# The first loads of an encoder layer in another order, and x shifted and scaled straight from PSUM

## The edit

The order of the first loads changes from modulation 0, 1, input 0, x first half, modulation 2, 3, x second half, input 2, to modulation 0, 1, 2, 3, x first half, input 0, x second half, input 2. The rest of the order stays. For tiles 0 to 3 of x, the copies from PSUM to SBUF go, and `uT_high` and `uT_low` read PSUM. The first input piece is split in two halves, woven between the tiles of u. On TensorE, the first x tiles come after the scale-and-shift products, and the second x tiles before tile 3 of the first units, and no longer after tile 0.

```diff
-    order = [("early", 0), ("early", 1), ("win", 0), ("early", 2), ("early", 3), ("win", 2),
+    order = [("early", 0), ("early", 1), ("early", 2), ("early", 3), ("win", 0), ("win", 2),
              ("early", 4), ("early", 5), ("win", 1), ("early", 6), ("early", 7)]
-X_AT = (3, 5)
+X_AT = (4, 5)
...
 # ScalarE
-                act.activation(uT_split[0][:, t, :], uT[:, t, :], ACT.Identity,
+                act.activation(uT_split[0][:, t, :], ps[:, 4 + t, :] if t < 4 else uT[:, t, :], ACT.Identity,
...
-            win_high(0)
-            xT_out(0)
-            xT_out(2)
-            for t in range(4):
-                uT_high(t)
+            uT_high(0)
+            win_high(0, (slice(0, PIECE // 2),))
+            uT_high(1)
+            win_high(0, (slice(PIECE // 2, PIECE),))
+            uT_high(2)
+            uT_high(3)
             win_high(2)
...
 # TensorE
             early_column(0, 0)
-            x_tiles(0)
             early_share(2)
             early_share(3)
             early_column(0, 1)
+            x_tiles(0)
...
-            wait_piece(0)
             for t in range(4):
+                pe.wait_ge(S["win_low_made"], t // 2 + 1)
                 pe.wait_ge(S["uT_split_done"], t + 1)
+                if t == 3:
+                    x_tiles(1)
                 for u in range(4):
                     ins = unit_tile(u, t)
-                if t == 0:
-                    x_tiles(1)
...
 # VectorE
-                step(dve.tensor_scalar(whole, uT[:, t, :], modc[:, SC_A * KT + t:SC_A * KT + t + 1],
-                                       modc[:, SH_A * KT + t:SH_A * KT + t + 1], ALU.mult, ALU.add))
-                dve.wait_ge(S["uT_high"], t + 1)
+                if t < 4:
+                    dve.wait_ge(S["uT_high"], t + 1)
+                    dve.tensor_scalar(whole, ps[:, 4 + t, :], modc[:, SC_A * KT + t:SC_A * KT + t + 1],
+                                      modc[:, SH_A * KT + t:SH_A * KT + t + 1], ALU.mult, ALU.add
+                                      ).then_inc(S["xT_dve"], 1)
+                    dve.wait_ge(S["xT_dve"], t + 1)
...
-            early_piece(0)
-            early_piece(1)
+            for n in range(4):
+                early_piece(n)
...
-            win_low(0)
-            early_piece(2)
-            xT_out(1)
-            xT_out(3)
-            early_piece(3)
             early_modc(0)
             dve.wait_ge(S["consts"], 1)
-            dve.wait_ge(S["xT_act"], 2)
-            for t in range(4):
-                uT_low(t)
+            uT_low(0)
+            win_low(0, 0)
+            uT_low(1)
+            win_low(0, 1)
+            uT_low(2)
+            uT_low(3)
             win_low(2)
```

More of the change, by code:

```diff
@@ L101, with parts_made @@
 FRONT_USES = [len(FRONT[s::RAW_SLOTS]) for s in range(RAW_SLOTS)]
-X_AT = (3, 5)
+X_AT = (4, 5)
 WIN_ORDER = [0, 2, 1] + list(range(3, WIN_PIECES))
+def parts_made(m):
+    return WIN_ORDER.index(m) + 2
 EARLY_SEGMENTS = (SC_A, SH_A)
@@ L387, in front_all_freed @@
             engine.wait_ge(S["mod_used"], 24)
-            engine.wait_ge(S["win_low_made"], WIN_PIECES)
+            engine.wait_ge(S["win_low_made"], WIN_PIECES + 1)
         def load_rows(engine, rows):
@@ L409, in _ @@
                     if old_kind == "win":
-                        sp_.wait_ge(S["win_low_made"], WIN_ORDER.index(old) + 1)
+                        sp_.wait_ge(S["win_low_made"], parts_made(old))
                     else:
@@ L729, in _, with win_high @@
                            ).then_inc(S["cond_exp"], 1)
-            def win_high(m):
+            def win_high(m, cols_of=(slice(0, PIECE),)):
                 n = FRONT_AT["win", m]
@@ L738, in win_high @@
                     act.wait_ge(*((S["first_half_used"], g + 1) if m % 2 == 0 else (S["unit_done"], 4 * g + 4)))
-                act.activation(split_piece(m % SPLIT_SLOTS, 0), raw_piece(n % RAW_SLOTS), ACT.Copy
-                               ).then_inc(S["front_split_h"], 1)
+                for cs in cols_of:
+                    act.activation(split_piece(m % SPLIT_SLOTS, 0)[:, cs], raw_piece(n % RAW_SLOTS)[:, cs], ACT.Copy
+                                   ).then_inc(S["front_split_h"], 1)
             def xT_out(t):
@@ L749, in uT_high @@
                     act.wait_ge(S["early_ready"], t // 4 + 1)
-                    act.wait_ge(S["xT_act"], 6 if t else 2)
-                    act.wait_ge(S["xT_dve"], 2)
-                act.activation(uT_split[0][:, t, :], uT[:, t, :], ACT.Identity,
+                if t < 4:
+                    act.wait_ge(S["xT_up"], t + 1)
+                elif t == 4:
+                    act.wait_ge(S["xT_act"], 4)
+                act.activation(uT_split[0][:, t, :], ps[:, 4 + t, :] if t < 4 else uT[:, t, :], ACT.Identity,
                                scale=modc[:, SC_A * KT + t:SC_A * KT + t + 1],
                                bias=modc[:, SH_A * KT + t:SH_A * KT + t + 1]).then_inc(S["uT_high"], 1)
-            win_high(0)
-            xT_out(0)
-            xT_out(2)
-            for t in range(4):
-                uT_high(t)
+            uT_high(0)
[4 more added lines that the diff above has]
+            uT_high(3)
             win_high(2)
@@ L999, in x_tiles @@
                 if half:
-                    pe.wait_ge(S["xT_act"], 2)
-                    pe.wait_ge(S["xT_dve"], 2)
+                    pe.wait_ge(S["xT_dve"], 4)
                 for t in range(4 * half, 4 * half + 4):
@@ L1082, in wait_piece @@
             def wait_piece(m):
-                pe.wait_ge(S["win_low_made"], WIN_ORDER.index(m) + 1)
-            wait_piece(0)
+                pe.wait_ge(S["win_low_made"], parts_made(m))
             for t in range(4):
+                pe.wait_ge(S["win_low_made"], t // 2 + 1)
                 pe.wait_ge(S["uT_split_done"], t + 1)
+                if t == 3:
+                    x_tiles(1)
                 for u in range(4):
                     ins = unit_tile(u, t)
-                if t == 0:
-                    x_tiles(1)
             ins.then_inc(S["first_half_used"], 1)
             wait_piece(2)
-            pe.wait_ge(S["xT_act"], 6)
+            pe.wait_ge(S["xT_act"], 4)
             for u in (4, 5, 6):
@@ L1506, in mod_piece, with win_low @@
                 dve.nop().then_inc(S["mod_used"], 1)
-            def win_low(m):
+            def win_low(m, part=None):
                 slot = FRONT_AT["win", m] % RAW_SLOTS
-                dve.wait_ge(S["front_split_h"], WIN_ORDER.index(m) + 1)
-                dve.tensor_tensor(split_piece(m % SPLIT_SLOTS, 1), raw_piece(slot),
-                                  as_f32(split_piece(m % SPLIT_SLOTS, 0)), ALU.subtract
+                dve.wait_ge(S["front_split_h"], parts_made(m) if part is None else part + 1)
+                cs = slice(0, PIECE) if part is None else slice(part * PIECE // 2, (part + 1) * PIECE // 2)
+                dve.tensor_tensor(split_piece(m % SPLIT_SLOTS, 1)[:, cs], raw_piece(slot)[:, cs],
+                                  as_f32(split_piece(m % SPLIT_SLOTS, 0))[:, cs], ALU.subtract
                                   ).then_inc(S["win_low_made"], 1)
-            def xT_out(t):
-                dve.wait_ge(S["xT_up"], t + 1)
-                dve.tensor_copy(uT[:, t, :], ps[:, 4 + t % 4, :]).then_inc(S["xT_dve"], 1)
             def early_modc(half):
@@ L1535, in uT_low @@
                 whole = tiles(region(M, "RE"))[:, t, :]
-                step(dve.tensor_scalar(whole, uT[:, t, :], modc[:, SC_A * KT + t:SC_A * KT + t + 1],
-                                       modc[:, SH_A * KT + t:SH_A * KT + t + 1], ALU.mult, ALU.add))
-                dve.wait_ge(S["uT_high"], t + 1)
+                if t < 4:
+                    dve.wait_ge(S["uT_high"], t + 1)
[3 more added lines that the diff above has]
+                    dve.wait_ge(S["xT_dve"], t + 1)
+                else:
+                    step(dve.tensor_scalar(whole, uT[:, t, :], modc[:, SC_A * KT + t:SC_A * KT + t + 1],
+                                           modc[:, SH_A * KT + t:SH_A * KT + t + 1], ALU.mult, ALU.add))
+                    dve.wait_ge(S["uT_high"], t + 1)
                 dve.tensor_tensor(uT_split[1][:, t, :], whole, as_f32(uT_split[0][:, t, :]), ALU.subtract
@@ L1571, in _ @@
             early_modc(1)
-            dve.wait_ge(S["xT_act"], 6)
+            dve.wait_ge(S["xT_act"], 4)
             for t in range(4, KT):
```

## The computation

```python
cond = silu(c)
mod = cond @ w_mod + b_mod                        # 1024 x 6144 weights
sh_a, sc_a, g_a, sh_f, sc_f, g_f = split(mod, 6)
u = x * (1.0 + sc_a) + sh_a                       # x: 512 tokens x 1024
y = hybrid_mixer(u, w_in, ...)                    # proj = u @ w_in (1024 x 3592), attention, w_out
x = layer_norm(alpha * x + (1.0 + g_a) * y, ...)
# then a mixture of 16 experts, top 2 for each token, and a second layer_norm
```

## Baseline

| what | before |
|---|---|
| median of 3 runs | 1021.28 us (1021.06 to 1023.68) |
| profiled execution, its own time | 1021.9 us |
| span in the profile | 1020.2 us |
| mean granted TensorE clock | 0.979 |
| busy: PE, DVE, ACT, POOL | 96%, 84%, 57%, 14% |
| chain that ended last, by engine | PE 88%, DVE 7%, DMA 2% |
| DMA, mean over the span | 310 GB/s |
| matmuls of the products, 128x512 | 391 ns mean of one |

### Profiler output for the unedited kernel

The page is one execution under the profiler, slowest core; times in us unless marked ns, Lnnn a source line. Parts: engine busy times, 40 slices in busy tenths (PEclk is TensorE's granted clock), DMA queues, the critical chain, the costliest instruction groups (busy, mean ns, idle before and its releaser), DMA issues.

```text
span 1020.2 us, 13082 instructions
## 1 busy us (share of the span) xinstructions
PE 978.8 (96%) x4572; PEld 791.1 (78%) x4580; DVE 855.5 (84%) x785; ACT 582.9 (57%) x487; POOL 138.7 (14%) x166
## 2 busy tenths in 40 slices
PE   4999999999999998899999999999999999999986
PEld 4778888777777865788888888888888888888862
DVE  5898748388883558899999999989999999998987
ACT  1343221267771142677777777777777777777720
POOL 3012200221223522010011000000000000000030
PEclk9899999999999969999999999999999999999999
DMA  9999934745536156999999999999999999999942
GB/s 330 342 364 411 411 123 115 271 132 166 154 104 220 52 175 219 351 389 391 389 411 380 392 378 401 379 391 380 400 393 390 387 401 392 390 378 412 365 158 110
DMA packets 93822, 316.21 MB, mean 310 GB/s; under 512 B 7392, under 2 KB 7488, under 8 KB 93792
## 3 DMA queue, kind: packets, MB, share of 16 engines
q1 hardware_dynamic: 82720, 280.54, 73.5%
q0 software_dynamic: 7520, 26.33, 7.0%
q10 hardware_dynamic: 3552, 8.96, 2.2%
HBM read 290.08 MB, written 25.72 MB: 310 GB/s over the span
## 4 chain that ended last, share of the span: by engine, by line
PE 88%; DVE 7%; DMA 2%; issue 1%; ACT 1%; POOL 0%; SPq 0%; DVEq 0%; POOLq 0%; ACTq 0%
PE ps L1054 72%; PE ps L1387 3%; DMA RAW_f<-in_w_mod_dram 1%; PE ps L1239 1%; PE ps L1196 1%; PE ps L1327 1%; PE ps L1173 1%; PE ps L1068 1%; PE ps L1226 1%; PE ps L1184 1%; PE ps L1448 1%; PE ps L1206 1%; PE ps L1038 1%; PE ps L1224 1%; DMA RAW_f<-expert_rows,dest 1%
## 5 line engine op out<-in xcount | busy, mean ns | idle before, releaser
L1054 PE MATMUL ps<-SPLIT_f32r,RE_f32r 128*128 128x512 f32 x2576 | 610.8, 391 | 3.8 <-DVE RE_f32r L1939 3.8
L1054 PEld LDWEIGHTS ps<-SPLIT_f32r,RE_f32r 128*128 128x128 f32 x2576 | 482.0, 188 | 104.1 <-issue 3.6
L1915 DVE TENSOR_TENSOR SPLIT_f32r<-RAW_f,SPLIT_f32r 128x2048 fp32r<-128x2048 f32 x204 | 462.9, 2288 | 38.5 <-ACT SPLIT_f32r L918 35.4
L918 ACT ACTIVATE SPLIT_f32r<-RAW_f 128x2048 fp32r<-128x2048 f32 x204 | 391.3, 1920 | 153.6 <-PE ps L1054 153.6
L1054 PE MATMUL ps<-RA_f32r,SPLIT_f32r 128*128 128x512 f32 x320 | 101.8, 396 | 2.1 <-DVE RE_f32r L1539 2.1
L680 POOL COPY row_now<-row_idx 128x1 int32 (+1 forms) x17 | 12.5, 735 | 471.8 <-PE ps L1387 471.8
L1054 PEld LDWEIGHTS ps<-RA_f32r,SPLIT_f32r 128*128 128x128 f32 x320 | 61.0, 191 | 15.0 <-issue 2.1
L1054 PE MATMUL ps<-RE_f32r,SPLIT_f32r 128*128 128x512 f32 x160 | 63.0, 394 | 0.0
L1512 DVE TENSOR_TENSOR SPLIT_f32r<-RAW_f,SPLIT_f32r 128x2048 fp32r<-128x2048 f32 x14 | 32.1, 2290 | 21.4 <-ACT SPLIT_f32r L739 20.7
L947 ACT ACTIVATE RE_f32r<-ps 128x1024 fp32r<-128x1024 f32 x35 | 35.5, 1015 | 22.0 <-PE ps L1387 22.0
L739 ACT ACTIVATE SPLIT_f32r<-RAW_f 128x2048 fp32r<-128x2048 f32 x14 | 26.6, 1910 | 33.6 <-PE ps L1054 17.1
(11 more groups left out here) (270 smaller groups left out, 951.3 us busy)
## 6 DMA issues: line engine op xcount, KB each, us to landing
RAW_f<-in_w_gate_dram SPq DMA_DIRECT2D x68, 1024.0 KB, 7.4
RAW_f<-in_w_up_dram SPq DMA_DIRECT2D x68, 1024.0 KB, 7.7
RAW_f<-in_w_down_dram SPq DMA_DIRECT2D x68, 1024.0 KB, 7.2
RAW_f<-in_w_mod_dram SPq DMA_DIRECT2D x24, 1024.0 KB, 11.1
RAW_f<-in_w_in_dram SPq DMA_DIRECT2D x14, 1024.0 KB, 10.5
RQ_f32r<-qk_rows SPq DMA_DIRECT2D x40, 256.0 KB, 4.1
expert_rows<-RA_f ACTq DMA_DIRECT2D x17, 512.0 KB, 7.1
qk_rows<-RQ_f32r POOLq DMA_DIRECT2D x32, 256.0 KB, 6.5
```

Source lines behind the costliest of these rows:

```text
L918: act.activation(split_piece(n0 % SPLIT_SLOTS, 0), raw_piece(n0 % RAW_SLOTS), ACT.Copy).then_inc(S["split_h"], 1)
L1054: ins = pe.matmul(out, lhs[a], rhs[b], start=first and n == 0, stop=last and n == 2)
L1915: dve.tensor_tensor(split_piece(n0 % SPLIT_SLOTS, 1), raw_piece(n0 % RAW_SLOTS), as_f32(split_piece(n0 % SPLIT_SLOTS, 0)), ALU.subtract).t ...
```

## Measured

The edit hardly moved the run time (-0.48%).

| what | before | after |
|---|---|---|
| first timing, medians (5 and 5 runs) | 1022.25 us | 1017.13 us |
| ratio, 95% interval | | 0.9952 (0.9937 to 0.9968) |
| second timing, medians (14 and 10 runs) | 1020.77 us | 1018.09 us |
| ratio, 95% interval | | 0.9976 (0.9966 to 0.9985) |
| span of the profiled execution | 1020.2 us | 1017.3 us |

The kernel became faster. The two intervals meet between 0.9966 and 0.9968; the second timing has more runs and gives 2.4 us (1.5 to 3.5, the ratio times 1020.8), and the two profiled spans differ by 2.9 us. A pair of single executions is no measure of the size: the profile taken with the second timing spans 1015.0 us, 5.2 less than before.

The account below looks back on a forecast made before the run. It took the way to the first product to bound the kernel, as TensorE heads the chain without a gap from 28.08 us. A start 3.8 us earlier, carried through, gave 1021.3 less 3.8, 1017.5 us, range 1015.5 to 1020.5.

Parts of the forecast that it names:

- Modulation two loads sooner: In the first loads: the fourth modulation piece lands at about 15.6 us, not 21.05; scale and shift are ready at about 20.3.
- What now stands behind it: Before the first product: a quarter of 3.41 us transposes, ScalarE 0.8, VectorE 1.4, half of 2.28; start at 24.3 us.
- The lead at the second columns: On TensorE: it reaches the columns of the second modulation pieces at about 44.6 us, 3.8 before the old 48.39.
- VectorE's list just keeps up: On VectorE: second modulation pieces end at 44.0 us, two earlier than 46.1, so TensorE at about 44.6 just doesn't wait.
- Nothing behind eats the lead: After the second columns: no TensorE wait shows that a shift would meet, so 3.8 us come off 1021.3.
- The way to the slower side: First products: TensorE, fed tile by tile, stays slow three more tiles, losing 6.6 us, about 1024 us; chance of slower 0.09.

## Looking back

### Why the prediction was right, and where its sizes were off

The main cause of the measured outcome: the third and fourth modulation pieces are summed before the input piece, so scale and shift of the first four x tiles are ready at 20.3 us and not at 26.3, the first product of the input projection starts at 24.79 us and not at 28.08, and TensorE, which hardly waits in the input projection, carries 3.07 us of that to the forget gate and still to 188 us. The repeated timing gives 2.4 us (1.5 to 3.5) for the whole kernel. With the old order of loads put back alone, the kernel took 1022.29 us beside 1020.58 before (ratio 1.0017, 1.0008 to 1.0026), so the gain hangs on that order. With the order alone and no engine's list changed, it took 6.6 us more than before (ratio 1.0065), because VectorE waited 9.07 us in its old order for the input piece. The order of loads and the order of the lists are one change.

Step by step:

- **Modulation two loads sooner: right.** The prediction had the fourth modulation piece at 15.6 us and scale and shift at 20.3; the profile has 15.73 and 20.3.
- **What now stands behind it: too short by half a us.** It forecast the first product at 24.3 us, with a quarter of the transposes, a tile on ScalarE, a tile on VectorE and half an input piece ahead of it; it came at 24.79. Those four terms are 4.2 us, and put behind its own 20.3 they give 24.5, so 0.2 us was lost in the adding. The transposes did not have to wait for scale and shift, which gave 0.26 us back. From the start of the transposes at 20.04 us, the chain holds 0.97 us for the first tile, 0.79 on ScalarE, 0.82 and 0.69 on VectorE and 1.15 for the half piece, 4.42 us in all, and another 0.33 us passes between the engines. That is 0.56 us above the four terms: 0.33 for these gaps, which its sum did not have, 0.12 for the transposes and 0.11 for VectorE, whose first operation takes 0.82 us from PSUM where the same one took 0.55 from SBUF.
- **The lead at the second columns: 3.06 us, not 3.8.** This is the term that was mis-sized. Besides the late start (3.29 us ahead, not 3.8), 0.2 us went to one more product at the slow pace: from the first product to the columns it is 20.54 us, and was 20.31. A lead of 3.06 us on the old median gives 1018.2 us.
- **VectorE's list just keeps up: true, but with less room than it sounds.** It forecast the second modulation sums to end at 44.0 us and TensorE to be there at 44.6; they came at 44.8 and 45.33. VectorE's lead there was 1.3 us, where two were forecast. In another execution, whose products did not start slowly, TensorE did wait, 0.94 and 0.44 us, and gained only 0.45 us over the first profile at the forget gate. So VectorE, 1.3 us earlier than before at its two low parts, limits what a still earlier first product could bring.
- **Nothing behind eats the lead: right to 188 us, not settled after it.** It is 3.07 us at the forget gate and at 188 us. Further on two single executions can't tell: the same difference is 3.5 us at 391 us, 2.3 at 963 and 2.9 in the spans, and 5.2 in the spans with the repeated execution.
- **The way to the slower side did not open.** It was that the products, fed tile by tile, would stay slow for three more tiles. Starts of products lay 0.43 us apart until 29.19 us and 0.23 us after; in the kernel before, the change of pace came at about 32 us. In these two executions either kernel started with some ten slow products, all in the first tile's twelve.

The forecast time, 1017.5 us, was the old median, 1021.28, less 3.8. It met the first 1017.13 us closely partly by luck: that timing gave 5.1 us between its medians, the repetition 2.7 (1020.77 to 1018.09). The likeliest outcome was put at faster by over 0.3%; the first timing has that (0.48%), the repetition, with more runs, has 0.24%, with 0.3% still in its interval (0.15% to 0.34%). So the direction and the way are shown, and the size by the repetition, 1.5 to 3.5 us, is below the 3.8 forecast.

The copies left out are a small part of the gain, and the halves of the first input piece a larger one. With the copies to SBUF put back the second columns came 0.12 us later and the ratio to before was 0.9976, the same as that of the changed kernel. With the first input piece whole, in a single execution, the first product came 1.23 us later and the columns 0.65; what that is worth in time is open. The later places of the two groups of x transposes were not tried alone.

### What to carry to other kernels

When the first product waits for several loads, try first the one with the longest chain of work behind it, and change every engine's list with the load queue: with the queue alone changed this kernel lost 6.6 us, with the lists and the rest of the change but not the queue 1.7, with both it won 2.4 in the timing with more runs. Count the hand-overs between engines in the sum, since here they took 0.33 us of a chain of 4.75. A lead at the start is worth only what the next engine's list can follow, so read that list's own advance (here 1.3 us) before paying for more.

### What the runs showed of the hardware

The granted clock in the profile seems to have missed a slow stretch. These are windows (start and end, length, busy us and instructions of PE, PEld, DVE, ACT and POOL, then the granted clock, DMA share, GB/s) of the kernel before:
```profile
30.00:32.00 2.00, 2.00 (x6) 1.57 (x5) 1.97 (x4) 1.06 (x1) 0.00 (x0) 0.50 1.06 388
33.00:35.00 2.00, 2.00 (x19) 1.96 (x17) 1.93 (x4) 1.51 (x4) 0.00 (x0) 1.00 1.05 385
```
of the changed kernel:
```profile
20.00:28.00 8.00, 6.76 (x25) 5.74 (x25) 6.14 (x9) 6.10 (x7) 0.00 (x0) 1.00 1.05 386
28.00:33.00 5.00, 5.00 (x21) 4.05 (x20) 4.90 (x6) 0.49 (x1) 0.00 (x0) 1.00 1.06 388
```
and TensorE's timeline of the changed kernel:
```profile
25.78 1.06 PE L1065 MATMUL ps<-RA_f32r,SPLIT_f32r 128*128 128x512 f32 x2
26.63 0.63 PE L1065 MATMUL ps<-RE_f32r,SPLIT_f32r 128*128 128x512 f32 x1
...
29.53 0.63 PE L1065 MATMUL ps<-RA_f32r,SPLIT_f32r 128*128 128x512 f32 x2
29.99 0.40 PE L1065 MATMUL ps<-RE_f32r,SPLIT_f32r 128*128 128x512 f32 x1
...
35.24 1.91 PE L1015 MATMUL ps<-ident,RQ_f 128*128 128x128 f32 x16
```
From the first of a pair of products to the product behind the pair, two distances, it is 0.85 us at first (25.78 to 26.63) and 0.46 us later (29.53 to 29.99): 0.43 and 0.23 us from start to start. The same two paces show in the kernel before, 0.43 us up to about 32 us, where the clock is recorded at 0.50, and 0.23 us from 34.8 us on, where it is recorded at 1.00. In the changed kernel it is recorded at 1.00 from the start to 48 us. The x transposes point the same way: 16 of them took 3.65 us at 19.90 us and 1.91 us at 35.24 us, both recorded at 1.00. The likeliest reading, not shown directly, is that the slow products ran at the lower of the two levels (1.2 and 2.4 GHz) and the record doesn't have it, so the distance of starts is the better sign near the start of a program. The Trainium skill, page "TensorE: Matmul & The Clock Gate", section "Seeing it yourself", warns that recorded clock events have been seen to be unreliable; this trace agrees (1.00 recorded beside 0.43 us from start to start).

The pace at the start also differs from one execution to the next. The repeated execution of the changed kernel started its products 0.23 us apart from the second on, after the same work on TensorE up to then and the same 1.24 us of idle time, and the slow pace cost the first one some 2 us (ten products by 0.2 us), of which the repeated one gained 0.45 us at the forget gate, as TensorE then waited for VectorE. Its x transposes too had taken 3.65 us. What decides the pace is not shown.

VectorE's multiply and add on 128x512 float32 took 0.81 us from PSUM and 0.54 from SBUF, while ScalarE's took 0.77 to 0.78 us from PSUM and 0.80 to 0.81 from SBUF. The Trainium skill, page "VectorE: DVE Perf Modes", section "Why PSUM operands drop a tier", has float32 from PSUM at the single rate, where its table has this operation at twice that from SBUF; the trace agrees in the direction, with a factor of 1.5 in time and not two (0.81 beside 0.54).
